# Moving the softmax finalization of an attention head into the key loop of the next head

### What is the reference?

```python
# group A, block-sparse: softmax over the own block and at most 3 past blocks
probs = softmax(concat(logits))             # logits = q k^T * 64**-0.5, masked
out   = sum over blocks of probs @ v
out_a = rms_norm(merge_heads(out), out_norm_a)
...
# group D, differential: two softmax maps, causal, scale 32**-0.5
a  = softmax(q1 k1^T) - lam * softmax(q2 k2^T)
od = a @ v
od = rms_norm(od, diff_subln_g, eps=1e-5) * (1.0 - lam_init)    # per head
```

### What was edited?

The finalization of a head becomes a function that is put on a list and called in the next head's loop, at its second key tile: in the block-sparse attention after the scores, exponential and due products of that key tile, in the differential one after the products of the first key tile and ahead of the exponentials of the second. In the differential attention the second map's reciprocal goes to the buffer `lnv` rather than to `rden`, and the norm of a query tile goes onto a second list, which is called one head later still. What is left on the lists is called after the last head of the pair.

```diff
@@ -614,6 +614,7 @@
                         for j in range(4):
                             S.op("pe", lambda j=j, tpsb=tpsb: nc.tensor.transpose(tpsb[0:72, j * 128:(j + 1) * 128], bstg4[:, j, :], IDENT), r=["bstg", "cmat"], w=[tk], inc=(j == 3))
                         ACT(qb[hh][64:72, :], tpsb[64:72, 0:512], AF.Copy, r=[tk], w=[("Qb", qt, hh)])
+                defer = []
                 for qt in range(NT):
                     qb = Qa[qt]
                     for hh in range(2):
@@ -636,10 +637,19 @@
                             pend.append(pv_)
                             if len(pend) > 2:
                                 pend.pop(0)()
+                            if kt == 1:
+                                for f in defer:
+                                    f()
+                                defer = []
                         for f in pend:
                             f()
-                        attn_finalize_recip(O, ok, rden)
-                        TTo("dve", catT[hh * 64:(hh + 1) * 64, c, sl(qt)], O[0:64, :], rden[0][0:64, :], ALU.mult, r=[ok, rden[1]], w=[("cat", c, qt)])
+                        def fin_(O=O, ok=ok, hh=hh, c=c, qt=qt):
+                            attn_finalize_recip(O, ok, rden)
+                            TTo("dve", catT[hh * 64:(hh + 1) * 64, c, sl(qt)], O[0:64, :], rden[0][0:64, :], ALU.mult, r=[ok, rden[1]], w=[("cat", c, qt)])
+                        defer.append(fin_)
+                for f in defer:
+                    f()
+                defer = []
             if l == 0:
                 dump("oa_pre", catT[:, 0, 0:512], [("cat", 0, 0)])
             for t in range(NT):
@@ -699,7 +709,8 @@
                     proj(ps, pk, wq, wqk, cs, rf, kf)
                     rope_apply(ps, pk, qt, R32, zbr, t1, t2)
                     TTo("dve", qd, t1[0], t2[0], ALU.add, r=[t1[1], t2[1]], w=[("Qd", qt)])
-                pend_n = None
+                defer = []
+                defer2 = []
 
                 def qmask(qt):
                     for g in range(4):
@@ -727,6 +738,11 @@
                             for f in pend:
                                 f()
                             pend = []
+                            if kt == 1:
+                                for f in defer:
+                                    f()
+                                defer = defer2
+                                defer2 = []
                             for m_ in range(2):
                                 sp_, sk = cur[m_]
                                 P, Pk = Pr.next()
@@ -737,15 +753,14 @@
                                 pend.append(pv_)
                         for f in pend:
                             f()
-                        hs = slice(hh * 64, (hh + 1) * 64)
-                        attn_finalize_recip(Os[0][0], Os[0][1], rden)
-                        TTo("dve", t1[0][0:64, :], Os[0][0][0:64, :], rden[0][0:64, :], ALU.mult, r=[Os[0][1], rden[1]], w=[t1[1]])
-                        attn_finalize_recip(Os[1][0], Os[1][1], rden)
-                        TTo("dve", t2[0][0:64, :], Os[1][0][0:64, :], rden[0][0:64, :], ALU.mult, r=[Os[1][1], rden[1]], w=[t2[1]])
-                        STT(od[hs, :], t2[0][0:64, :], NEGLAM[0:64, :], t1[0][0:64, :], ALU.mult, ALU.add, r=[t1[1], t2[1], "lt"], w=[("od", qt % 2, hh)])
-                        if hh == 0 and pend_n is not None:
-                            pend_n()
-                            pend_n = None
+                        def fin_(Os=Os, hh=hh, qt=qt, od=od):
+                            hs = slice(hh * 64, (hh + 1) * 64)
+                            attn_finalize_recip(Os[0][0], Os[0][1], rden)
+                            TTo("dve", t1[0][0:64, :], Os[0][0][0:64, :], rden[0][0:64, :], ALU.mult, r=[Os[0][1], rden[1]], w=[t1[1]])
+                            attn_finalize_recip(Os[1][0], Os[1][1], (lnv, "lnv"))
+                            TTo("dve", t2[0][0:64, :], Os[1][0][0:64, :], lnv[0:64, :], ALU.mult, r=[Os[1][1], "lnv"], w=[t2[1]])
+                            STT(od[hs, :], t2[0][0:64, :], NEGLAM[0:64, :], t1[0][0:64, :], ALU.mult, ALU.add, r=[t1[1], t2[1], "lt"], w=[("od", qt % 2, hh)])
+                        defer.append(fin_)
                         if hh == 0 and qt + 1 < NT:
                             qmask(qt + 1)
                     def norm_(qt=qt, od=od, c=c):
@@ -755,9 +770,11 @@
                         MM(ps, BLK2, q_, True, True, r=[qk_, "cmat"], w=[pk])
                         rstd_from(ps, pk, 1.0 / 64, 1e-5)
                         STT(catT[:, 6 + c, sl(qt)], od, GS, rstd, ALU.mult, ALU.mult, r=[("od", qt % 2, 0), ("od", qt % 2, 1), "rstd", "lt"], w=[("cat", 6 + c, qt)])
-                    pend_n = norm_
-                pend_n()
-                pend_n = None
+                    defer2.append(norm_)
+                for f in defer + defer2:
+                    f()
+                defer = []
+                defer2 = []
             if l == 0:
                 dump("od", catT[:, 6, 0:512], [("cat", 6, 0)])
             mstream.done()
```

### What does the profiler show before the change?

How to read it: one execution, slowest core, us unless ns; L and a number is a source line. 1 busy time by engine, 2 the same in 40 slices (tenths; PEclk the granted TensorE clock), 3 DMA queues, 4 the chain that set the end, 5 groups by cost and what they waited for, 6 DMA issues and landing times.

```text
span 3539.5 us, 40516 instructions; the slowest of 8 cores (3516.5 to 3539.5 us)
## 1 busy us (share of the span) xinstructions
PE 2480.7 (70%) x11049; PEld 1034.8 (29%) x11248; DVE 1648.6 (47%) x3036; ACT 1747.2 (49%) x3378; POOL 156.8 (4%) x179
## 2 busy tenths in 40 slices
PE   1476476758477888888745664766494688888878
PEld 0232223233122333333312322232241233333323
DVE  3422413142257484764754314131513584755846
ACT  3154475832437464654433463857214474644633
POOL 0220000000010000000012100000000000000000
PEclk7676788878698999999866867888696899999989
DMA  4994001011053333332229910010102433333323
GB/s 119 104 91 42 12 1 19 1 24 14 0 72 120 117 114 113 116 121 87 42 38 99 97 19 12 1 19 1 26 13 28 86 109 105 117 121 131 108 76 117
DMA packets 240971, 234.48 MB, mean 66 GB/s; under 512 B 142288, under 2 KB 205520, under 8 KB 238192
## 3 DMA queue, kind: packets, MB, share of 16 engines
q0 software_dynamic: 201136, 69.81, 19.1%
q1 hardware_dynamic: 39616, 162.06, 13.6%
HBM read 293.25 MB, written 42.99 MB: 95 GB/s over the span
## 4 chain that ended last, share of the span: by engine, by line
PE 44%; DVE 20%; ACT 18%; issue 15%; DMA 2%; DVEq 1%; ACTq 1%; SPq 0%; POOL 0%; POOLq 0%
PE ps L367 44%; ACT arena L375 16%; DVE arena L379 10%; DVE arena L389 6%; DVE arena L393 2%; ACT L375 2%; DVEq L147 1%; DMA arena<-xT 1%; DMA arena<-w_in 1%; DVE arena L386 1%; DVE arena L611 1%; PE ps L615 1%; ACTq L147 1%; DVE arena L384 0%; DMA arena<-pos 0%
## 5 line engine op out<-in xcount | busy, mean ns | idle before, releaser
L367 PE MATMUL ps<-arena 128*128 128x512 bf16 (+5 forms) x10921 | 2464.7, 374 | 977.1 <-ACT arena L375 594.4
L367 PEld LDWEIGHTS ps<-arena 128*128 128x128 bf16 (+2 forms) x11120 | 1023.0, 103 | 2420.6 <-issue 1672.7
L375 ACT ACTIVATE arena<-ps 128x512 bf16<-128x512 f32 (+7 forms) x2144 | 989.2, 498 | 1394.8 <-PE ps L367 883.9
L389 DVE SCALAR_TENSOR_TENSOR arena<-arena 128x512 f32<-128x512 f32 (+3 forms) x1120 | 814.4, 750 | 357.3 <-ACT arena L375 257.9
L379 DVE TENSOR_TENSOR arena<-arena 128x512 bf16<-128x512 f32 (+7 forms) x702 | 446.6, 651 | 261.2 <-ACT arena L375 217.0
L375 ACT ACTIVATE arena<-arena 128x512 bf16<-128x512 f32 (+4 forms) x798 | 471.9, 634 | 148.9 <-DVE arena L379 99.5
L379 DVE TENSOR_TENSOR arena<-ps,arena 128x512 f32<-128x512 f32 (+4 forms) x288 | 181.8, 631 | 724.0 <-ACT arena L375 678.9
L375 ACT ACTIVATE arena<-ps,arena 128x512 f32<-128x512 f32 (+1 forms) x384 | 295.5, 770 | 103.9 <-PE ps L367 103.9
L393 DVE COPY arena<-ps 128x512 f32<-128x512 f32 x64 | 43.7, 691 | 328.4 <-PE ps L367 328.4
L375 ACT ACT_TABLE_LOAD x52 | 66.7, 1283 | 138.2 <-DVE arena L379 52.3
L401 POOL DMA_DIRECT2D wup_s<-w_up x88 | 75.8, 1596 | 138.0 <-issue 138.0
(11 more groups left out here) (17 smaller groups left out, 82.4 us busy)
## 6 DMA issues: line engine op xcount, KB each, us to landing
arena<-wup_s SPq DMA_DIRECT2D x176, 512.0 KB, 3.4
arena<-wdn_s SPq DMA_DIRECT2D x64, 704.0 KB, 4.1
wup_s<-w_up POOLq DMA_DIRECT2D x88, 256.0 KB, 23.8
arena<-w_out POOLq DMA_DIRECT2D x32, 512.0 KB, 6.6
wdn_s<-w_down POOLq DMA_DIRECT2D x16, 704.0 KB, 18.7
arena<-w_in POOLq DMA_DIRECT2D x20, 512.0 KB, 9.4
arena<-xT SPq DMA_DIRECT2D x8, 1024.0 KB, 19.0
outT<-arena SPq DMA_DIRECT2D x8, 1024.0 KB, 3.9
```

Source lines behind the costliest of these rows:

```text
L367: S.op("pe", lambda: nc.tensor.matmul(out, lhsT=lhsT, rhs=rhs, start=start, stop=stop, **kw), r=r, w=w, inc=inc)
L375: S.op("act", lambda: nc.scalar.activation(out=out, in_=in_, func=func, **kw), r=r, w=w)
L389: S.op("dve", lambda: nc.vector.scalar_tensor_tensor(out=out, in0=in0, scalar=scalar, in1=in1, op0=op0, op1=op1), r=r, w=w)
```

### What were the times without the change?

| what | value |
|---|---|
| time, median of 2 runs | 3690.84 us (3672.14 to 3709.54) |
| profiled execution, its own time | 3541.03 us |
| its span on the slowest core (core 0) | 3539.5 us |
| spans of the 8 cores | 3516.5 to 3539.5 us |
| granted TensorE clock, mean over the cores | 0.834 to 0.849 |
| busy: TensorE, VectorE, ScalarE | 2480.7 (70%), 1648.6 (47%), 1747.2 us (49%) |
| chain that ended last: TensorE, VectorE, ScalarE, issue | 44%, 20%, 18%, 15% |

### What was predicted before the run?

The prediction took a chain between ScalarE and TensorE as the bound around the change, no work being removed. Savings of 35 + 5 + 13 = 53 us led to an expected 3635 us, range 3535 to 3690.

### Faster or slower?

New time over old: 0.9948, so faster.

Median of 21 executions: 3525.03 us, against 3545.40 us for the kernel before over 20. The ratio is 0.9948 with a 95% interval of 0.9925 to 0.9971, so the change makes the kernel 0.5% faster, some 18 us (0.0052 x 3545.4).

The account below looks back on a forecast made before the run.

Parts of the forecast that it names:

- the time would fall, and by less than 2%: Whole kernel: chances 0.32 faster by over 2%, 0.64 within 2%, 0.04 slower; 3635 us expected.
- the sum: Whole kernel: savings at differential heads, norms inside the loop and block-sparse heads, 35 + 5 + 13 = 53 us.
- 35 + 5 us for the differential heads: Differential attention: 1.1 us saved at each of 32 heads, 0.4 us more at the 12 with a norm inside the loop.
- 13 us for the block-sparse heads: Block-sparse attention: 0.4 us saved at each of 32 heads, where TensorE had idled 1.69 us.
- the shared reciprocal costs 0.95 us per differential head: Differential finalization: ScalarE idles 0.95 us until VectorE has consumed the shared reciprocal; the second buffer removes it.
- the deferral saves time because TensorE has products to do in the meantime: Both attentions' head boundaries: two exponentials go ahead of the finalization, giving TensorE products; part of the idle time reappears later.
- 1.1 us per differential head: Differential head boundary: estimated saving at each of 32 heads, where TensorE had stood 2.56 us.
- 0.4 us at each of the 12 norms: Differential heads with a norm inside the loop: 0.4 us saved beyond the 1.1 us, 5 us in all.
- the prediction's 4.61 us: Differential boundary with the previous tile's norm: TensorE idled 4.61 us, the norm's matmul standing ahead of the next scores.
- the scores behind the last products: Head boundary: next head's scores still stand behind the last products, so part of the idle time reappears one key tile later.
- shorter gaps might keep the clock up and carry the change past 2%: TensorE after idle gaps: about half speed; shorter gaps may keep its clock up in some heads, adding 30 to 60 us.
- The strongest way to end slower: Differential key loop: ScalarE pairs starve TensorE, its clock drops more often, some 2 us per head net, 3755 us; slower 0.04.

### Why was the prediction wrong?

The kernel became 0.5% faster, about 18 us, and the cause is the second reciprocal buffer in the differential attention, with which the second map's reciprocal no longer waits for the first one's buffer. With that buffer alone the kernel took 0.9922 of the time before (0.9903 to 0.9940), against 0.9948 (0.9925 to 0.9971) for the whole change; with the deferral alone, the finalization put into the next head's loop and the buffer shared as before, it took 1.0113 (1.0071 to 1.0155). The deferral, which gives the change its name, is a loss that the buffer more than pays for: the intervals of the first two overlap, but the differential stages (first score to last product and norm of each pair of heads, summed) tell them apart, 500.4 us before, 466.8 us with the buffer alone and 480.3 us with both.

- That the time would fall, and by less than 2%: right. The size was not: the sum gave 53 us, the measured ratio gives 18. Its 35 + 5 us for the differential heads came out at 20.1 us, its 13 us for the block-sparse heads at nothing (1.5 us more, within noise). The range, 3535 to 3690 us, missed 3525 us because it was laid around a time before of 3690.84 us, while the median of 20 executions is 3545.4 us and the profiled execution on record had taken 3541.03 us. Laid around 3545.4 us a range as wide would have held the result, by its width and not by its terms.
- That the shared reciprocal costs 0.95 us per differential head and the second buffer takes it away: right. ScalarE's idle time between the two reciprocals was 30.3 us over 32 heads and became 0, and with the buffer alone those stages fell by 33.6 us, from 500.4 to 466.8 us.
- That the deferral saves time because TensorE has products to do in the meantime: this is the step that failed. It was credited with the part of 1.1 us per differential head that the buffer does not explain, with 0.4 us at each of the 12 norms, and with 0.4 us at each of 32 block-sparse heads, by following TensorE's gaps. Such a gap did shrink (2.95 to 1.58 us on one core at a boundary without a norm; with a norm it did not, 4.23 and 4.52 us, where the prediction's 4.61 us came from a core with missing matmul records), but it did not set the length of the boundary: with the buffer alone the gap was longer, 2.17 us, and the boundary shorter, 5.45 against 6.0 us. ScalarE's row of work set it in the differential stages: last exponentials, finalization, next exponentials, in order, with nearly the same busy time in either order (394.7 us before, 393.5 us in the change).
- What the deferral put in its place: a head's first score stands in TensorE's order behind the last products. While the finalization came first, ScalarE worked during that time; now it waits there. In the differential stages that wait went from 0.4 to 22.5 us, while the wait for the last products, which the deferral takes away, fell only from 10.7 to 2.1 us. With the buffer in both kernels, the deferral makes these stages 13.5 us longer (466.8 to 480.3 us). In the block-sparse stages, where there is no second buffer to gain from, 24.2 us of new wait meet 14.2 us less wait for the last products and 7.4 us less inside the loop: 253.2 and 254.7 us, no change. The prediction named the scores behind the last products, and charged them only to TensorE.
- That this order is the cause was shown by turning it: with the first scores issued ahead of the last products, the whole change's stages fell from 480.3 to 470.2 us (differential) and from 254.7 to 242.9 us (block-sparse). In the differential stages that is 10.1 of the 13.5 us; it is one execution, without an interval.
- That shorter gaps might keep the clock up and carry the change past 2%: half right. The mean granted clock of the differential stages rose from 0.825 to 0.858. But the buffer alone, at 0.831, is 13.5 us faster in them: the higher clock did not make up for ScalarE's new waits.
- The strongest way to end slower, that finalization inside the loop would starve TensorE and lower its clock, did not happen to the change, but did to the deferral alone: those stages took 533.1 us, 1.0 us per head more than before, at a clock of 0.804. How much of that the clock made is not shown, since no run holds it fixed.

The Trainium skill, page Perfetto Trace Analysis, section Identifying the Most-Contended Engine, says to find the limiting engine by its occupancy and to judge TensorE otherwise than by matmul busy time. The trace agrees for the differential attention: over one head pair of before ScalarE was busy 99.36 of 126 us and TensorE's weight loads 35.17 us (its matmuls 88.40 us), and the time that the buffer gave back was that of ScalarE's waits. The same page's section Optimization Strategy says that the same gap repeating on an engine that should be full can mean that there are too few buffers. The trace agrees: the 0.95 us gap ahead of the second reciprocal, once in each of 32 heads, went when that reciprocal got a buffer of its own.

### What carries over to other kernels?

Before moving work on an in-order engine, write down its queue across the boundary and ask what it will wait for in the new order; a move that takes a wait away in one place uncovers whatever that work used to hide. A gap on an engine is worth its length only if that engine's next instruction is what the stage waits for: here TensorE's gap was longer at the boundary with the buffer alone (2.17 us) than with the deferral added (1.58 us), and the former was the faster (5.45 and 6.0 us). When a change has two parts, time each alone: here one gained 0.8% and the other lost 1.1%.

### What did the hardware show that was not expected?

The two parts do not add: in the differential stages the buffer alone gave -33.6 us and the deferral alone +32.7 us, which would sum to -0.9 us, and the two together gave -20.1 us, so the deferral costs 13.5 us with the buffer and 32.7 us without it. The traces show what goes with that: 16 us more waits inside the loop without the buffer, and a granted clock of 0.804 against 0.858. Right behind the gap at one boundary it was 0.52 with the deferral alone (2.89 us of gap) and 1.00 with the whole change (1.58 us). But with the buffer alone, where these stages are shortest, it was 0.57 there too (2.17 us of gap), so the clock behind this one gap does not by itself order the times. A wait of 0.95 us on ScalarE thus cost 1.65 us per head where the deferral is in place (533.1 less 480.3 us, over 32 heads), and 1.05 us where it is not (33.6 us over 32); how much of the difference is the clock stays open.
